# Encoder kernel on one core: norm vectors loaded as rows and turned on TensorE, head vectors loaded later, turned tokens awaited in pairs

**Trace summary.** One profiled execution on the slowest core, in us unless ns is written; L12 is line 12 of the kernel. 1 busy time (PEld: TensorE's weight loads), 2 busy tenths in 40 slices (PEclk: granted clock), 3 DMA queues, 4 the chain that ended last, 5 costly groups with the idle time before them and its releaser, 6 DMA issues. The chain is left out here.

```text
span 1472.7 us, 18719 instructions
## 1 busy us (share of the span) xinstructions
PE 1400.7 (95%) x6812; PEld 744.9 (51%) x6812; DVE 544.2 (37%) x1238; ACT 278.8 (19%) x543; POOL 33.3 (2%) x41
## 2 busy tenths in 40 slices
PE   4989979999999999999969997999999999999996
PEld 1445455454544545445449964645454444545443
DVE  1367253233232332323334982422223232332323
ACT  1026220111111111111112451111111111111111
POOL 3020000000000000000010000000000000000000
PEclk9999989999999999999979998899999999999998
DMA  9979864999999999999981317489999999999991
GB/s 359 358 247 325 339 243 175 380 421 421 422 422 422 422 422 422 422 422 422 424 319 44 158 72 271 186 346 394 420 419 410 412 412 421 402 421 408 416 409 47
DMA packets 88160, 510.94 MB, mean 347 GB/s; under 512 B 23736, under 2 KB 25831, under 8 KB 29359
## 3 DMA queue, kind: packets, MB, share of 16 engines
q1 hardware_dynamic: 84191, 507.81, 85.2%
q10 hardware_dynamic: 3552, 2.24, 0.5%
q0 software_dynamic: 368, 0.25, 0.1%
HBM read 507.20 MB, written 3.06 MB: 346 GB/s over the span
## 5 line engine op out<-in xcount | busy, mean ns | idle before, releaser
L1571 PE MATMUL bank<-ring,W 128*64 128x512 f32 x1088 | 239.4, 592 | 1.8 <-issue 1.0
L1609 PE MATMUL bank<-ring,W 128*64 128x512 f32 x1056 | 241.1, 598 | 0.0
L1571 PE MATMUL bank<-ring,hT 128*64 128x512 f32 x1024 | 225.2, 592 | 0.0
L1405 DVE SCALAR_TENSOR_TENSOR split<-bank,W,split 128x512 fp32r<-128x512 f32 x132 | 99.1, 751 | 190.1 <-ACT split L1233 185.5
L1451 PE MATMUL bank<-pick,split 128*128 128x256 f32 x1120 | 166.7, 292 | 0.0
L1379 DVE TENSOR_TENSOR W<-W,bank 128x256 f32<-128x256 f32 x66 | 40.9, 620 | 336.5 <-ACT W L1223 336.5
L1571 PEld LDWEIGHTS bank<-ring,W 128*64 128x64 f32 x1088 | 79.5, 137 | 155.4 <-issue 155.4
L1571 PEld LDWEIGHTS bank<-ring,hT 128*64 128x64 f32 x1024 | 73.6, 137 | 146.2 <-issue 146.2
L1550 PE MATMUL bank<-split,pickT 128*128 128x512 f32 x528 | 140.6, 408 | 3.3 <-DVE split L1405 3.3
L1451 PEld LDWEIGHTS bank<-pick,split 128*128 128x128 f32 x1120 | 142.3, 190 | 1.0 <-issue 1.0
L1233 ACT ACTIVATE split<-bank,W 128x512 fp32r<-128x512 f32 x132 | 90.7, 687 | 244.3 <-PE bank L1609 244.3
(11 more groups left out here) (252 smaller groups left out, 1053.4 us busy)
## 6 DMA issues: line engine op xcount, KB each, us to landing
ring<-in_exp_w_gate SPq DMA_DIRECT2D x132, 1024.0 KB, 10.9
ring<-in_exp_w_up SPq DMA_DIRECT2D x132, 1024.0 KB, 13.0
ring<-in_exp_w_down SPq DMA_DIRECT2D x132, 1024.0 KB, 11.2
ring<-in_ada_w SPq DMA_DIRECT2D x40, 1024.0 KB, 7.6
W<-in_ada_w SPq DMA_DIRECT2D x8, 1024.0 KB, 16.3
ring<-in_pw_w SPq DMA_DIRECT2D x4, 2048.0 KB, 12.6
ring<-in_w_in SPq DMA_DIRECT2D x4, 1952.0 KB, 12.0
ring<-in_w_out SPq DMA_DIRECT2D x1, 4096.0 KB, 16.4
```

The costliest lines, as they stand in the source:

```text
L1405: dve.scalar_tensor_tensor(O_lo[:, cols], banks[6 + h][:, :], gslot[:, 0:1], O_hi[:, cols].bitcast(F32), ALU.mult, ALU.subtract).then_inc( ...
L1571: last = pe.matmul(banks[4][64 * b:64 * b + 64, :], xgT[v][:, k, c0:c0 + 64], gu(slot(2 * u + b), k), start=(k == 0), stop=(k == KC - 1))
L1609: last = pe.matmul(banks[6 + h][64 * b:64 * b + 64, :], UT[:, j, 64 * b:64 * b + 64], down(slot(2 * u + b), j, h), start=(j == 0), stop=(j ...
```

**Old kernel.**

- median of 3 runs: 1472.3 us (1471.29 to 1472.4)
- profiled execution, own time: 1474.55 us
- its span in the profile: 1472.7 us
- TensorE matmul busy: 1400.7 us (95%)
- VectorE busy: 544.2 us (37%)
- ScalarE busy: 278.8 us (19%)
- HBM read over the span: 507.20 MB, 346 GB/s
- mean granted TensorE clock: 0.976

**Computes.**

```python
c_act = jax.nn.silu(c)
for l in range(2):
    mod = (c_act @ ada_w[l] + ada_b[l])[:, None, :]          # 6144 values
    sh1, sc1, g1, sh2, sc2, g2 = jnp.split(mod, 6, axis=-1)
    h = rms_norm(x, norm1_w[l]) * (1 + sc1) + sh1
    mix = attention_mixer(h, ...) if l == 0 else conformer_conv(h, ...)
    x = x + g1 * mix
    h = rms_norm(x, norm2_w[l]) * (1 + sc2) + sh2
    x = x + g2 * moe_ffn(h, ...)        # 64 experts, top 8, and one shared
```

**Change tried.** Three 4 KB-row loads on ScalarE's queue replace four loads of 32-byte pieces; eight transposes after the first norm's transposes turn the 16 rows into columns in bank 5, and VectorE copies them to `small`. GpSimd issues the loads of the head weights only when seven units are multiplied. `wait_h` becomes `wait_h_chunk(eng, s, k)`, placed ahead of the first use of each pair of chunks in attention, router and convolution; the projection takes token block 1 (banks 4 to 7) ahead of block 0 (banks 0 to 3), and block 0's first matmul waits for all chunks.

```diff
-        def wait_h(eng, s):
-            eng.wait_ge(s["h_dve"], 4)
-            eng.wait_ge(s["h_act"], 4)
+        def wait_h_chunk(eng, s, k):
+            v = k // 4 * 2 + 2
+            if k // 2 % 2:
+                eng.wait_ge(s["h_act"], v)
+            else:
+                eng.wait_ge(s["h_dve"], v)
...
+        norm_rows = W[0:16, TT * D:TT * D + D]
+        norm_cols = small[:, 208:336].rearrange("p (r k) -> p k r", k=KC)
...  # attention, gpsimd
                     norm_pool(pool, ns)
+                    pool.wait_ge(ada_done, KC - 1)
                     with nc.allow_non_contiguous_dma("rows for every partition, columns"):
                         pool.dma_start(qaw, q_a_norm_w[0].partition_broadcast(P)).then_inc(vecs_in, 16)
...  # attention, scalar
-                        act.dma_start(nw[:, 0], norm1_w.rearrange("l (p k) -> p l k", k=KC)).then_inc(vec_in, 16)
-                        act.dma_start(nw[:, 1], norm2_w.rearrange("l (p k) -> p l k", k=KC)).then_inc(vec_in, 16)
-                        for l in range(2):
-                            act.dma_start(bcol[:, l], ada_b[l].rearrange("(j p k) -> p j k", p=P, k=KC)
-                                          ).then_inc(vec_in, 16)
+                    act.dma_start(norm_rows[0:2, :], norm1_w).then_inc(vec_in, 16)
+                    act.dma_start(norm_rows[2:4, :], norm2_w).then_inc(vec_in, 16)
+                    act.dma_start(norm_rows[4:16, :], ada_b.rearrange("l (j n) -> (l j) n", j=6)).then_inc(vec_in, 16)
...  # attention, vector
-                    dve.wait_ge(vec_in, 64)
+                    dve.wait_ge(rows_turned, 1)
+                    own.link(dve.tensor_copy(norm_cols, banks[5][:, 0:16 * KC].rearrange("p (k r) -> p k r", k=KC)))
                     dve.wait_ge(picked, 1)
...  # attention, tensor
                     norm_pe(pe, ns)
+                    pe.wait_ge(vec_in, 48)
+                    for k in range(KC):
+                        last = pe.transpose(banks[5][:, 16 * k:16 * k + 16], norm_rows[:, k::KC], ident[0:16, 0:16])
+                    last.then_inc(rows_turned, 1)
                     multiply_units(pe, 3, KC, banks[7], c_rep0)
...
-                    wait_h(pe, ns)
...
                     for k in (0, 2):
                         pe.wait_ge(win_in[k // 2], 16)
-                        for t in range(TT):
+                        wait_h_chunk(pe, ns, k)
+                        for t in (1, 0):
+                            if k == 0 and t == 0:
+                                for c in (2, 4, 6):
+                                    wait_h_chunk(pe, ns, c)
                             for n in range(4):
                                 project(t, n, k, k + 2)
...  # experts, tensor
-                    wait_h(pe, ns)
                     pe.wait_ge(router_in, 32)
                     for t in range(TT):
                         for k in range(KC):
+                            if t == 0 and k % 2 == 0:
+                                wait_h_chunk(pe, ns, k)
...  # convolution, tensor
-                    wait_h(pe, ns)
                     pe.wait_ge(pw1_in, 64)
                     for m in range(KC):
                         for s in range(2):
                             for k in range(KC):
+                                if m == 0 and s == 0 and k % 2 == 0:
+                                    wait_h_chunk(pe, ns, k)
```

More of the change, by code:

```diff
@@ L327, in build_encoder @@
         skew_masked, toe_in, toe_stored = sem("skew_masked"), sem("toe_in"), sem("toe_stored")
-        vecs_in = sem("vecs_in")
+        vecs_in, rows_turned = sem("vecs_in"), sem("norm_rows_turned")
         win_in, wqkv_in = [sem(f"win_in{c}") for c in range(KC // 2)], sem("wqkv_in")
@@ L566, in _ @@
                     act.activation(csil, ccol, ACT.Silu).then_inc(c_silu, 1)
-                    with nc.allow_non_contiguous_dma("vectors by (p, k)"):
-                        act.dma_start(nw[:, 0], norm1_w.rearrange("l (p k) -> p l k", k=KC)).then_inc(vec_in, 16)
-                        act.dma_start(nw[:, 1], norm2_w.rearrange("l (p k) -> p l k", k=KC)).then_inc(vec_in, 16)
-                        for l in range(2):
-                            act.dma_start(bcol[:, l], ada_b[l].rearrange("(j p k) -> p j k", p=P, k=KC)
-                                          ).then_inc(vec_in, 16)
+                    act.dma_start(norm_rows[0:2, :], norm1_w).then_inc(vec_in, 16)
+                    act.dma_start(norm_rows[2:4, :], norm2_w).then_inc(vec_in, 16)
+                    act.dma_start(norm_rows[4:16, :], ada_b.rearrange("l (j n) -> (l j) n", j=6)).then_inc(vec_in, 16)
                     act.wait_ge(x_in, 16)
```

**Estimate beforehand.** The prediction took the start to be bound by the 1 MB units coming from memory. Start 3.0 us plus shorter waits 3.0 us made 6.0 us, so 1472.3 - 6.0 = 1466.3 us, range 1462.0 to 1471.5 us.

**Effect.** New time over old: 0.9961, so close to no change.

| | before | changed |
|---|---|---|
| median | 1472.12 us (6 runs, 1469.77 to 1473.97) | 1465.93 us (6 runs, 1463.47 to 1468.51) |
| ratio | | 0.9961, 95% interval 0.9947 to 0.9974 |
| profiled execution | 1474.55 us, span 1472.7 | 1468.51 us, span 1466.7 |

The change makes the kernel 5.7 us faster by the ratio (0.0039 x 1472.12), with an interval of 3.8 to 7.8 us. The two profiled executions lie above their medians by 2.4 and 2.6 us, so they may be compared.

The account below looks back on a forecast made before the run.

Parts of the forecast that it names:

- the shorter waits in the routers and the convolution: Two routers and convolution: TensorE's pauses of 1.16 us (twice) and 1.2 us nearly vanish, 3.5 us, counted as 3.0 us.
- the earlier start: Kernel start, bound by 1 MB units from memory: 3.5 us sooner, 3.0 us expected to reach the stage's end.
- The part up to the projection: Start: eighth unit sooner, counted as 2.6 us; projection starting on the first pair saves about 0.9 us of modulation.
- is then busy up to 75 us: After the projection's start: TensorE works up to 75 us, so the start sets the rest.
- The small packets: First 100 us: ScalarE's queue's packets take 1.3 us, GpSimd's head weights 2.2 us; eighth unit up to 3.5 us sooner.
- The way to the other side: Start: head weights collide with projection weights, TensorE stays longer at low clock; gain lost and 2 us more, 1474.3 us.

**Why the sum came out right and its terms did not.**

**The total.** 6.0 us were forecast, and the ratio gives 5.7 us (3.8 to 7.8). That the number is right is luck. The forecast had two terms of 3.0 us each: the shorter waits in the routers and the convolution, and the earlier start. The waits alone gave 6.6 us, more than twice their term, and the start alone gave nothing (2.4 us slower, 0.3 to 4.4). The two errors cancel.

**Main cause: shorter pauses of TensorE behind the norms, most of it through its clock.** With the pairwise waits in both routers and in the convolution as the only edit, the kernel took 1464.76 us against 1471.39 us before, 6.6 us less. The prediction had priced each of these waits by its idle time, 1.16 us in a router, and had taken TensorE's work behind it as unchanged. That was the step that failed by size. From the turning of the norm to the first product of the shared expert, the five routers traced with the wait for all eight chunks took 13.2, 13.5, 13.7, 15.1 and 15.1 us (mean 14.1), and the ten with pairwise waits took 9.7 to 10.1 us in eight cases and 13.0 and 13.2 us in two (mean 10.5). That is 3.6 us for each router, three times the 1.16 us. The convolution, from its norm to the next one, took 148.9 and 147.6 us with the full wait and 146.3 us on average (six traces) without, 2.0 instead of the forecast 1.2 us. Two routers and the convolution make 9.1 us by the traces, inside the interval of the 6.6 us (4.6 to 10.2). From the first product of the shared expert to the end of the kernel, all eight traces took 544.4 to 546.9 us, whatever the waits were: the gain of the second router stands in the router itself.

**How a pause of 1.2 us costs 3.6 us.** TensorE has stood 6.4 us for VectorE when it begins to turn the normed tokens, and its granted clock is 0.50 there (1.2 GHz). In the kernel before it paused 1.16 us more ahead of the second router and ran router and turning back at 0.50 (7.06 and 3.62 us); in the changed kernel it worked on and was at 1.00 (2.4 GHz) from about 916 us on (3.88 and 1.92 us). In three of the five routers with the pause (1.16, 1.31 and 1.45 us) the clock had come up by then and fell back to 0.50 in the middle of the router; in the other two it stayed low; all five turned the result back in 3.4 us or more. In eight of the ten without the pause it came up once and stayed, and the turning back took 1.92 us.

The pause can act through the clock or simply by a later start, by 1.4 us on average. To tell them apart, the full wait was put back in the second router alone: 1471.0 us. With seven transposes that nothing reads in that pause, and the router starting no earlier (5.09 and 5.13 us behind the turning), the kernel took 1462.47 us. In the one trace of each, filling alone took the stretch between the norm's turning and the shared product from 13.66 us down to 10.75 us, close to the 10.5 us that the pairwise waits reach on average. The Trainium skill, page "TensorE: Matmul & The Clock Gate", section "What's actually happening", has it that "the default state is throttled, and activity releases the throttle"; in the traces filling the pause with useless work was enough, which agrees. The same page's "What you observe" has the transition between the two levels shift by about 500 ns from run to run. The traces differ by more: two of the ten routers with pairwise waits stayed at the low clock throughout (6.92 us each, the first router in the changed kernel's own trace among them), with TensorE busy for all of 204 to 216 us in that one. So the pause is not the only thing that decides, and what else does stays open.

**The start: 3.5 us forecast, 3.0 of them to reach the end of the stage.** The part up to the projection was about right. The eighth unit came at 30.89 and 31.71 us with the old start and at 28.3 to 29.4 us (mean 28.8) in five traces with the new one, about 2.5 us sooner, where 2.6 were forecast. The projection began at 38.36 and 38.94 us and at 35.0 to 36.0 us (mean 35.5), 3.1 us sooner, where 3.5 were forecast. What failed is the sentence that TensorE "is then busy up to 75 us, so this start sets the rest": behind 75 us stands a wait that the rows of the start don't show. VectorE multiplies unit 13 (the fourteenth) ahead of the copy for the latent heads, and this multiplication began at 79.9 to 82.1 us in all eight traces, whatever the start. So the latent heads began at 84.10 us in the changed kernel and at 83.78 us before. The new start alone took 1474.31 us against 1471.39 us. At the end of the attention stage (the next norm's turning) the four traces with the changed start as it is stand at 199.6, 199.6, 203.4 and 203.4 us, mean 201.5, and the two with the old start at 201.6 and 201.7 us: on average nothing is left, though the four scatter by more than the gain that is looked for. With the copy moved ahead of unit 13 the latent heads began at 80.55 us, and other waits for VectorE followed; that kernel took 1463.24 us, with an interval that overlaps the changed kernel's.

**The small packets were no cost at the end.** The prediction counted 1.3 us for the 32-byte packets and 2.2 us for the head weights, which GpSimd fetches. The 32-byte packets went (2128 to 40), and with the head weights fetched early again the eighth unit came at 32.11 us, no sooner than the 30.89 and 31.71 us with these packets; so no saving from them can be seen. So it was the late fetch of the head weights, as far as this one trace against five shows, that brought the eighth unit forward. It did not make the kernel faster: with the head weights early it took 1463.38 us, with them late 1465.93 us, and the intervals overlap.

**The way to the other side** (a low clock through starting and stopping) named the right force with the wrong sign in the routers. In the start it was real: in the changed kernel's stall of 3.94 us the clock fell to 0.50, and the latent heads' eight products took 5.46 instead of 2.82 us.

**What stays open:** whether the new start costs 2.4 us or nothing (its own interval is 0.3 to 4.4 us slower, while the trace marks at the stage's end show no loss); why two routers without a pause stayed at the low clock; and why filling the pause gave 8.5 us in the medians where the traced router shows 2.9. From the second router's norm to the end of the kernel the filled one took 557.1 us, the one without filling 558.7, and the four with pairwise waits 554.2 to 556.7 us.

**What to carry to other kernels.**

Price a short pause of TensorE by what runs behind it at the low clock, not by its own length: where a longer wait has just gone before and small products follow, 1.2 us of pause cost 3.6 us here on average. Wait for each operand at its first use, and where a wait can't be shortened, try useless transposes in it (1471.0 to 1462.5 us with the second router's pause filled, 2.9 us of it seen in the router). Follow an early gain to the next engine that runs in program order behind a paced stream of loads before counting it: 2.66 us were gone 48 us later.

**What the runs showed of the hardware.**

The low clock outlasts steady work that has already resumed: in the second router before, 0.50 at 920 to 928 us with TensorE busy for all of the 8 us, and in the first router of the changed kernel 0.50 at 204 to 216 us with TensorE busy for all of the 12 us. It also falls behind a pause that is already over: with the full wait in the second router alone it was 1.00 in the pause of 1.45 us ahead of the router and 0.50 again from 911 us on. The granted clock at the same place differs between traces of one design (router 3.8 to 4.3 us in eight traced cases, 6.9 us in two), which alone moves the stretch up to the shared product by 3 us.

Head weights spread over the partitions in 368 packets (0.25 MB) take the stream of large loads down wherever they stand; fetched early they took 2.2, 2.2 and 3.2% of the first 100 us (three traces), fetched late 2.6 to 2.9% (five). DMA of 0 to 50 us in slices of 1.25 us, the kernel before (fetch at 10.5 us) and then the changed one (fetch at 28 us):

```profile
GB/s 0 30 216 387 445 427 365 431 414 408 408 244 273 239 307 228 421 387 420 433 420 419 426 445 413 437 462 437 450 401 393 388 419 426 426 419 419 360 426 229
```

```profile
GB/s 0 30 220 406 435 406 314 424 419 419 419 419 426 419 419 419 426 170 170 413 439 426 479 412 425 392 206 174 169 372 422 397 379 400 387 419 419 419 413 419
```

The low stretch (228 to 307 GB/s in five slices from 13.75 us) moved to 32.5 us (169 to 206 in three slices). It was not the 32-byte packets: with these gone and the head weights early again, the slices from 13.75 us are 315, 201, 411, 51 and 236 GB/s. A second hole opened at 21.25 us (170 in two slices), and all five traces with the late fetch have one there. It may be that the units now arrive sooner than TensorE frees their buffers while it turns the norm; no run tested that.

And with the router shorter, the chain of waits in the changed kernel runs through a load instead:

```profile
909.64 12.49 DMA W<-in_sh_w_down
922.17 7.14 PE bank L1489 x16
```

The shared expert's weights, issued at the stage's start, are now what the second experts' stage waits for: TensorE stood 1.00 us for them ahead of the first product, and 0.3 to 0.8 us in seven other routers that ran at the high clock.
